# A two-layer attention stack on one core: the search for a selection threshold split between VectorE and GpSimd, the row maximum written negated, and the input turned in by token tiles

## The chip, the core and the metric

The kernel runs on one NeuronCore of a Trainium2 chip as one launch. The metric is the device time of that launch in microseconds (us). The core has TensorE (PE, matrix products and transposes), VectorE (DVE), ScalarE (ACT), GpSimd (POOL), and SyncE (SP), which here only issues DMAs. Each engine runs its own list of instructions in order, and engines wait for one another on semaphores.

## What is computed

Two layers are applied to 1024 prompt tokens and 64 sample tokens of width 1024. The even layer has window attention and a recurrent mixer, the odd layer has a differential attention (kind "C" in the kernel) and an attention over the 256 best keys of a separate index score (kind "D"). The threshold search of the change belongs to that selection:

```python
def dsa_attention(q, k, v, q_idx, k_idx, w_idx, q_pos):
    n_sel = min(TOPK_MAX, L // 4)              # 256
    ...
    score = jnp.einsum('bqhd,bsd->bqhs', qib, k_idx) * IDX_DIM ** -0.5
    index = jnp.einsum('bqhs,bqh->bqs', jax.nn.relu(score), wb) * IDX_HEADS ** -0.5
    index = jnp.where(allowed[None], index, -jnp.inf)
    top_val, top_idx = lax.top_k(index, n_sel)
    ks, vs = gather(k, top_idx), gather(v, top_idx)
    s = jnp.einsum('bqkgd,bqskd->bqkgs', qg, ks) * HEAD_DIM ** -0.5
    ...
    p = jax.nn.softmax(s, axis=-1)
...
def reference(...):
    for layer in range(DEPTH):                 # 2
        mix = even_mix(x @ w_in_even, ...) if layer % 2 == 0 else odd_mix(x @ w_in_odd, ...)
        x = layer_norm(ALPHA * x + mix @ w_out)
        x = layer_norm(ALPHA * x + jnp.square(jax.nn.relu(x @ w_up)) @ w_down)
```

## The kernel before

**Opening.** `start` loads the constants, all eight prompt tiles in one DMA, and the sample rows (L966 to L969). ScalarE issues 19 small DMAs of parameters (L976 to L990). TensorE waits for the whole prompt, turns each of the nine token tiles by eight transposes into PSUM (L1019, two buffers), and VectorE copies each into `m.x` (L1001). A block of the program ends when all engines have finished it. `project_even` then loads the first weights (L213), ScalarE copies each of eight rows of `m.x` to a rounded "high" part (L452), VectorE splits the first weight tile (L223, L225) and subtracts to make the "low" parts (L480), and TensorE multiplies each weight tile in three passes, low by high, high by low, high by high (L239). ScalarE empties each finished tile (L455), 20 tiles in all.

**Odd attention.** Query tiles of 128 tokens are handled one after another, each as a C tile and a D tile with four rounds each; a round serves two heads, h = 0 and h = 1. `nk` is the number of keys. In a round, for each head, TensorE makes the scores in PSUM (L2097 to L2106), VectorE takes the row maximum (`maximum`, L2214) and turns its sign (L2217), ScalarE takes exponentials with it as bias (L2197), TensorE turns the probabilities (L2123), ScalarE moves them (L2206), and TensorE multiplies by the values (L2139). `normalise` scales the output (L2229 to L2256). TensorE's list for a round is: turn h = 0, values h = 0, turn h = 1, scores of the next round, values h = 1. So the next scores follow the exponential of h = 1.

While the rounds of tiles D(qt - 1) and C(qt) run, VectorE also finds for the next D tile the 256th best index score of each row, bit by bit: 32 steps, four in each of the eight rounds (`select`). A step counts the keys at or above the bound over the whole index tile (L2374, which ends with a read of the accumulator), compares the count with the wanted one (L2390, one column), and flips bits of the bound (L2391, one column). `make_penalty` then turns the bound into a mask. This happens for seven index tiles: six of prompt queries, with 384 to 1024 keys in steps of 128, and one of the sample with 2112 keys. VectorE's list for a round i of a prompt tile is:

```python
for h in t.f.units[1:]:
    maximum(dve, t, i, h)            # h = 1 of this round
select(dve, t.topk, early)           # three steps
maximum(dve, *after, 0)              # h = 0 of the next round
normalise(dve, t, i)                 # waits for the values of this round
select(dve, t.topk, steps[len(early):])   # the fourth step
```

For the sample's C tile one head unit is used and the next maximum comes first; two steps stand before `normalise` and two behind it. GpSimd has no instruction in these rounds.

## Time and profile before

| what | value |
|---|---|
| time, median of 3 runs | 4016.97 us (4011.05 to 4019.09) |
| the profiled execution: its time, and the span of its instructions | 4016.99 us, 4015.2 us |
| mean granted TensorE clock | 0.917 |
| busy: PE, DVE, ACT, POOL | 87%, 48%, 22%, 3% of the span |
| the nine opening tiles, up to the first matmul of the even layer | 39.54 us |
| VectorE's counting instructions (L2374) | 231, together 265.4 us |

The profile is of one execution. Times in it are from the first instruction. A row of the timeline gives the start, the duration, the engine and line, what is written from what, its shape, and in brackets how long the engine had been idle and what ended that. Busy shares are averages over stages with different limits.

### The profile page before, as it was taken

What the parts mean: (1) busy time and instruction counts of PE and PEld (TensorE: products, weight loads), DVE (VectorE), ACT (ScalarE), POOL (GpSimd) and SP (SyncE); (2) the same over time, 40 slices, a digit from 0 to 9 for tenths busy, and PEclk for the clock granted to TensorE, in tenths of its full rate; (3) what the DMA queues carried; (4) which work ended last, traced back from release to release, by engine and by line L of the source; (5) the groups of instructions that cost most, each with busy time, mean ns of one, the idle gap of its engine ahead of it and who ended that gap; (6) DMA issues with size and microseconds to landing.
All of it is one profiled execution on the core that took longest, in us unless ns stands there. A gap on an engine that the chain in (4) does not pass through costs nothing. (4 is left out here: it accounts for less than half of the span.)

```text
span 4015.2 us, 61405 instructions
## 1 busy us (share of the span) xinstructions
PE 3484.3 (87%) x26603; PEld 3173.9 (79%) x26603; DVE 1923.4 (48%) x3293; ACT 890.8 (22%) x1664; POOL 109.8 (3%) x51
## 2 busy tenths in 40 slices
PE   7988579968999999989996777787866899999996
PEld 6987369858999999989994445554546799999996
DVE  4416776535423232353213788887746532323245
ACT  1006311120301010102004444444431210101011
POOL 0010000002000000020000000000001100000001
PEclk9999589979999999999995688998887899999998
DMA  3101000021111111113210000002211011111111
GB/s 102 47 21 45 6 4 4 5 73 37 37 43 48 43 43 46 45 37 99 82 27 18 1 1 1 1 1 53 63 45 42 27 48 43 43 48 43 43 48 45
DMA packets 245730, 151.05 MB, mean 38 GB/s; under 512 B 33701, under 2 KB 239930, under 8 KB 244698
## 3 DMA queue, kind: packets, MB, share of 16 engines
q1 hardware_dynamic: 244504, 146.92, 12.3%
q8 instruction: 216, 3.54, 0.4%
q14 instruction: 48, 0.39, 0.0%
q10 hardware_dynamic: 962, 0.20, 0.0%
HBM read 127.08 MB, written 19.79 MB: 37 GB/s over the span
## 5 line engine op out<-in xcount | busy, mean ns | idle before, releaser
L239 PE MATMUL psum<-rounded,rounded 128*128 128x364 f32 x13464 | 2271.9, 330 | 66.0 <-DVE rounded L320 31.0
L239 PEld LDWEIGHTS psum<-rounded,rounded 128*128 128x128 f32 x13464 | 2256.1, 189 | 76.0 <-issue 64.4
L786 ACT ACTIVATE arena<-psum 128x1092 f32<-128x1092 f32 x64 | 69.4, 1084 | 1194.0 <-PE psum L239 1194.0
L800 DVE CAST rounded<-arena 128x1092 fp32r<-128x1092 f32 x64 | 46.7, 730 | 529.2 <-ACT arena L789 529.2
L225 DVE TENSOR_TENSOR rounded<-arena,rounded 128x1024 fp32r<-128x1024 f32 x187 | 276.7, 1479 | 6.5
L1554 PE MATMUL psum<-arena 64*64 64x64 f32 x8160 | 256.9, 220 | 23.9 <-POOL arena L1738 12.5
L1554 PEld LDWEIGHTS psum<-arena 64*64 64x64 f32 x8160 | 246.3, 136 | 35.4 <-DVE arena L1691 18.4
L2374 DVE TENSOR_SCALAR_CACHE_REDUCE arena<-arena 128x384 f16<-128x384 f32 (+6 forms) x231 | 265.4, 1149 | 4.3
L2139 PE MATMUL psum<-arena 128*128 128x128 f32 (+2 forms) x1424 | 217.3, 301 | 52.1 <-ACT arena L2206 50.1
L2139 PEld LDWEIGHTS psum<-arena 128*128 128x128 f32 (+1 forms) x1424 | 193.5, 210 | 77.0 <-issue 42.7
L223 DVE CAST rounded<-arena 128x1024 fp32r<-128x1024 f32 x187 | 128.6, 688 | 243.5 <-PE psum L239 229.2
L813 DVE TENSOR_TENSOR arena<-arena,psum 128x1092 f32<-128x1092 f32 x48 | 62.1, 1293 | 369.2 <-PE psum L239 369.2
L2123 PE MATMUL psum<-arena 128*128 128x128 f32 (+1 forms) x712 | 130.4, 314 | 75.8 <-ACT arena L2197 74.9
L2097 PE MATMUL psum<-arena 64*128 64x512 f32 (+5 forms) x464 | 143.7, 655 | 52.5 <-ACT arena L2183 20.3
L2214 DVE TENSOR_REDUCE arena<-psum 128x1 f32<-128x128 f32 (+8 forms) x136 | 115.8, 851 | 144.6 <-PE psum L2106 87.0
L2197 ACT ACTIVATE arena<-psum,arena 128x128 f32<-128x128 f32 (+8 forms) x136 | 110.9, 816 | 276.7 <-DVE arena L2217 276.4
L2123 PEld LDWEIGHTS psum<-arena 128*128 128x128 f32 (+1 forms) x712 | 91.1, 159 | 95.5 <-ACT arena L2197 93.2
L2097 PEld LDWEIGHTS psum<-arena 64*128 64x128 f32 (+1 forms) x464 | 60.4, 239 | 112.0 <-issue 94.5
L2206 ACT ACTIVATE arena<-psum 128x512 f32<-128x512 f32 (+3 forms) x240 | 107.8, 480 | 90.3 <-PE psum L2123 89.1
L350 ACT ACTIVATE arena<-arena 128x1092 f32<-128x1092 f32 x32 | 35.9, 1120 | 357.9 <-DVE arena L694 183.3
L2312 PE MATMUL psum<-arena 128*128 128x512 f32 (+2 forms) x200 | 88.4, 607 | 12.7 <-ACT arena L2331 11.0
L1385 PE MATMUL psum<-arena 64*128 64x364 f32 (+1 forms) x96 | 54.1, 756 | 50.8 <-ACT arena L1414 18.7
(245 smaller groups left out, 2619.6 us busy)
## 6 DMA issues: line engine op xcount, KB each, us to landing
arena<-in_w_ff_up SPq DMA_DIRECT2D x128, 256.0 KB, 3.2
arena<-in_w_ff_down SPq DMA_DIRECT2D x128, 256.0 KB, 3.0
arena<-in_w_in_odd SPq DMA_DIRECT2D x44, 256.0 KB, 3.2
arena<-in_w_in_even SPq DMA_DIRECT2D x40, 256.0 KB, 3.4
x_kept<-arena SPq DMA_DIRECT2D x2, 4368.0 KB, 12.5
arena<-x_kept SPq DMA_DIRECT2D x2, 4368.0 KB, 13.4
arena<-in_x_prompt SPq DMA_DIRECT2D x1, 4096.0 KB, 18.0
arena<-in_cache_c_v SPq DMA_DIRECT2D x4, 1024.0 KB, 8.1
```

The costliest lines, as they stand in the source:

```text
L223: nc.vector.tensor_copy(rounded(m, high), low).then_inc(self.weights_high, 1)
L225: nc.vector.tensor_tensor(rounded(m, low), low, rounded(m, high), ALU.subtract).then_inc(self.weights_split, 1)
L239: last = nc.tensor.matmul(m.ps[:, out:out + TB], rounded(m, w)[:, k, :], rounded(m, x(k))[:, b * TB:(b + 1) * TB], start=(k == 0 and n == ...
L1554: last = nc.tensor.matmul(out[o:o + 64, h, :], tile(lhsT, t)[o:o + 64, h, :], tile(rhs, t)[o:o + 64, h, :], start=(i == 0), stop=(i == len ...
L2097: nc.tensor.matmul(out(h, b, n), lhsT, keys[rows, b:b + n], start=True, stop=False)
L2123: last = nc.tensor.transpose(bank(m, bank_of(t, local, i))[0:k, (kt - a) * 128:(kt - a) * 128 + 128], probs_of(t, i)[:, h * TP + kt * 128: ...
L2139: last = nc.tensor.matmul(bank(m, OUT_BANK)[:, at:at + width], pt[0:k, h * 8 + kt, :], v, start=(kt == 0), stop=(kt == t.groups[-1][1] - 1))
L2197: nc.scalar.activation(probs_of(t, i)[:, h * TP:h * TP + t.nk], m.ps[:, h * 1024:h * 1024 + t.nk], ACT.Exp, bias=low[:, h:h + 1], accum_ou ...
L2206: last = nc.scalar.activation(pt[:, h * 8 + a:h * 8 + full, :], src[:, 0:full - a, :], ACT.Copy)
L2214: nc.vector.tensor_reduce(top[:, h:h + 1], m.ps[:, h * 1024:h * 1024 + t.nk], AX.X, ALU.max)\
L2312: nc.tensor.matmul(bank(m, c % 4)[:, 0:n], queries_i[:, s, :], keys[:, b:b + n], start=True, stop=True).then_inc(index_made, 1)
L2374: tested_by(dve, nc.vector.tensor_scalar(ranks_of(t), index[:, 0:t.nk], than, 0.0, op, ALU.add, accum_out=counted))
```

## The change

Three things change.

The opening: the prompt comes in as one DMA for each token tile, in four groups with semaphores of their own; only the 128 columns of the identity are loaded ahead of it, the other constants behind the first four weight tiles, whose loads move into `start`. ScalarE copies each turned tile from PSUM straight to the rounded high part, VectorE subtracts that from PSUM to the low part, so that `m.x` is not written whole until `join` adds the two parts. PSUM has four buffers in place of two. The first weight tile is split in `start`. Five of ScalarE's small DMAs are issued behind the fourth token tile.

The maximum: the reduction writes the negated maximum, and the instruction that turned the sign is gone.

The search: of each step VectorE keeps the count. The comparison and the new bound are computed on GpSimd, by arithmetic on the two 16-bit halves of the bound, and VectorE waits for GpSimd before the next count. The four steps of a round are placed one behind the maximum of h = 1, one behind the next maximum of h = 0, one inside `normalise`, and one behind it.

```diff
 def join(m, pool, joined):
-    high = m.high.rearrange("p (k t) -> p k t", k=8)
+    high, low = rounded(m, m.high.rearrange("p (k t) -> p k t", k=8)), rounded(m, m.x)
+    whole = m.nc.alloc_sbuf_tensor_at("x_joined", [128, 8 * T], F32, offset=m.arena_at + 4 * m.x_at)
+    m.x_whole = whole[:, :]
     for k in range(8):
-        m.nc.gpsimd.tensor_tensor(m.x[:, k, :], rounded(m, m.x[:, k, :]), rounded(m, high[:, k, :]), ALU.add)\
+        m.nc.gpsimd.tensor_tensor(whole[:, k * T:k * T + T], low[:, k, :], high[:, k, :], ALU.add)\
             .then_inc(joined, 1)
...
+def even_loads(m, u, slot):
+    w = weight_view(m.io["w_in_even"][0])
+    tile = EVEN_TILES[u]
+    if tile < 4:
+        return grouped_columns(slot, w, 0, tile)
+    at = {16: 512, 17: 640, 18: 2304, 19: 2432}.get(tile, 256 + 128 * tile)
+    return halves(slot, w[:, :, at:at + 128])
...
@@ project_even @@
-            for u in range(tiles):
-                ring.load(sp, 0, u, True, lambda slot: loads(u, slot))
+            for u in range(SLOTS, tiles):
+                ring.load(sp, 0, u, True, lambda slot: even_loads(m, u, slot))
+            sp.wait_ge(m.consts_loaded, 16)
             sp.wait_ge(last_moved, 1)
...
-                ready = (lambda k: pe.wait_ge(ring.x_split, ring.operands + k + 1)) if u == 0 else None
-                ring.multiply(pe, 0, u, lambda k: high[:, k, :], lambda k: m.x[:, k, :], ready)
+                if u == 0:
+                    pe.wait_ge(ring.x_split, ring.operands + 8)
+                ring.multiply(pe, 0, u, lambda k: high[:, k, :], lambda k: low[:, k, :])
...
-            for k in range(8):
-                nc.scalar.activation(rounded(m, high[:, k, :]), m.x[:, k, :], ACT.Copy).then_inc(ring.x_high, 1)
...
-                ring.split(dve, 0, 0, u, True)
-                if u == 0:
-                    for k in range(8):
-                        dve.wait_ge(ring.x_high, ring.operands + k + 1)
-                        nc.vector.tensor_tensor(rounded(m, m.x[:, k, :]), m.x[:, k, :], rounded(m, high[:, k, :]),
-                                                ALU.subtract).then_inc(ring.x_split, 1)
+                if u:
+                    ring.split(dve, 0, 0, u, True)
...
@@ start @@
+    groups = [range(0, 1), range(1, 3), range(3, 6), range(6, 9)]
+    tokens = [nc.alloc_semaphore(f"tokens_loaded{g}") for g in range(len(groups))]
...
-            sp.dma_start(m.const, io["consts"][:, 0:m.nconst]).then_inc(consts, 16)
-            sp.dma_start(natural[:, 0:8, :], io["x_prompt"][0].rearrange("(t p) d -> p t d", p=128))\
-              .then_inc(prompt, 16)
-            sp.dma_start(natural[0:TS, 8, :], io["x_sample"][0]).then_inc(sample, 16)
+            sp.dma_start(m.const[:, 0:128], io["consts"][:, 0:128]).then_inc(tokens[0], 16)
+            for g, held in enumerate(groups):
+                for t in held:
+                    if t < 8:
+                        sp.dma_start(natural[:, t, :], io["x_prompt"][0, t * 128:t * 128 + 128])\
+                          .then_inc(tokens[g], 16)
+            sp.dma_start(natural[0:TS, 8, :], io["x_sample"][0]).then_inc(tokens[3], 16)
+            for u in range(SLOTS):
+                ring.load(sp, 0, u, True, lambda slot: even_loads(m, u, slot))
+            sp.dma_start(m.const[:, 128:], io["consts"][:, 128:m.nconst]).then_inc(consts, 16)
...
-            act.dma_start(m.sink, io["sink_a"].partition_broadcast(128).rearrange("p a h -> p (a h)"))\
...
+            nc.scalar.activation(m.om[:, 7:8], m.om[:, 7:8], ACT.Copy)
+            for t in range(9):
+                n = 128 if t < 8 else TS + T - TE
+                act.wait_ge(turned, t + 1)
+                nc.scalar.activation(high[:, :, t * 128:t * 128 + n],
+                                     m.ps[:, (t % 4) * 1024:(t % 4) * 1024 + 1024]
+                                     .rearrange("p (k t) -> p k t", k=8)[:, :, 0:n], ACT.Copy).then_inc(raised, 1)
+                if t == 3:
+                    act.dma_start(m.sink, io["sink_a"].partition_broadcast(128).rearrange("p a h -> p (a h)"))\
+                       .then_inc(sinks, 16)
+                    for v, name in enumerate(("lam_q1_c", "lam_k1_c", "lam_q2_c", "lam_k2_c")):
...
+        @block.gpsimd
+        def _(pool):
+            nc.gpsimd.memset(natural[TS:TS + T - TE, 8, :], 0.0).then_inc(padded, 1)
...
-                n = 128 if t < 8 else TS
-                dve.wait_ge(turned, t + 1)
-                nc.vector.tensor_copy(m.x[:, :, t * 128:t * 128 + n],
...
+                if t == 8:
+                    ring.split(dve, 0, 0, 0, True)
+                dve.wait_ge(raised, t + 1)
+                nc.vector.tensor_tensor(low[:, :, cols], m.ps[:, (t % 4) * 1024:(t % 4) * 1024 + 1024]
+                                        .rearrange("p (k t) -> p k t", k=8)[:, :, 0:n], high[:, :, cols], ALU.subtract)\
+                    .then_inc(moved, 1)
+            dve.wait_ge(moved, 9)
+            nc.vector.memset(m.om[:, 6:7], 0.0).then_inc(ring.x_high, 8)
+            nc.vector.memset(m.om[:, 7:8], 0.0).then_inc(ring.x_split, 8)
...
-            pe.wait_ge(consts, 16)
-            pe.wait_ge(prompt, 16)
+                for g, held in enumerate(groups):
+                    if t == held[0]:
+                        pe.wait_ge(tokens[g], 16 * max(2, len(held)))
...
-                if t >= 2:
-                    pe.wait_ge(moved, t - 1)
+                if t >= 4:
+                    pe.wait_ge(moved, t - 3)
...
@@ odd_attention @@
-        nc.vector.tensor_reduce(top[:, h:h + 1], m.ps[:, h * 1024:h * 1024 + t.nk], AX.X, ALU.max)\
-            .then_inc(*t.f.V[h].step("max"))
-        dve.wait_ge(t.f.V[h].sem, t.f.V[h].done(r, "max"))
-        nc.vector.tensor_scalar(low[:, h:h + 1], top[:, h:h + 1], -1.0, None, ALU.mult)\
+        nc.vector.tensor_reduce(low[:, h:h + 1], m.ps[:, h * 1024:h * 1024 + t.nk], AX.X, ALU.max, negate=True)\
             .then_inc(*t.f.V[h].step("low"))
...
-    def normalise(dve, t, i):
+    def normalise(dve, t, i, between):
...
+        between()
         dve.wait_ge(N.sem, N.done(r, "lam"))
         dve.wait_ge(t.f.O[last].sem, t.f.O[last].done(r, "out"))
...
-            bit = 1 << (31 - n)
-            count_above(dve, t, bound, ALU.is_ge)
-            tested_by(dve, nc.vector.tensor_scalar(too_high, counted, wanted, float(bit), ALU.is_lt, ALU.mult))
-            tested_by(dve, nc.vector.scalar_tensor_tensor(out=bound_bits, in0=too_high, scalar=bit >> 1, in1=bound_bits,
-                                                          op0=ALU.bitwise_xor, op1=ALU.bitwise_xor))
+            if n > 1:
+                dve.wait_ge(bound_moved, 31 * t.number + n - 1)
+            nc.vector.tensor_scalar(ranks_of(t), index[:, 0:t.nk], bound, 0.0, ALU.is_ge, ALU.add,
+                                    accum_out=counted).then_inc(counted_on, 1)
+
+    def move_bound(pool, t):
+        for n in range(1, 32):
+            bit, done = 1 << (31 - n), 31 * t.number + n
+            pool.wait_ge(counted_on, done)
+            nc.gpsimd.tensor_scalar(too_high, counted, wanted, -float(bit if n > 15 else bit >> 16), ALU.is_lt, ALU.mult)\
+                .then_inc(compared, 1)
+            pool.wait_ge(compared, done)
+            half, part = (bit >> 1, bound_low) if n > 15 else (bit >> 17, bound_high)
+            if n == 15:
+                nc.gpsimd.memset(bound_low, 1 << 15)
+            nc.gpsimd.tensor_scalar(part, part, too_high, float(half), ALU.add, ALU.add).then_inc(bound_moved, 1)
...
     def make_penalty(dve, t):
+        dve.wait_ge(bound_moved, 31 * t.number + 31)
...
                     first = EACH * (i + (4 if t.kind == "C" else 0))
                     steps = range(first, first + (EACH if t.topk else 0))
-                    early = steps[:-1] if len(t.f.units) > 1 else steps[:2]
                     for h in t.f.units[1:]:
                         maximum(dve, t, i, h)
                     if t.sample and after:
                         maximum(dve, *after, 0)
-                    select(dve, t.topk, early)
+                    select(dve, t.topk, steps[0:1])
                     if after and not t.sample:
                         maximum(dve, *after, 0)
-                    normalise(dve, t, i)
-                    select(dve, t.topk, steps[len(early):])
+                    select(dve, t.topk, steps[1:2])
+                    normalise(dve, t, i, lambda: select(dve, t.topk, steps[2:3]))
+                    select(dve, t.topk, steps[3:4])
...
+        @block.gpsimd
+        def _(pool):
+            for before, _ in runs:
+                if before and before != "cache":
+                    move_bound(pool, before)
```

## Rows read from the trace of the kernel before

**Rows 1.** Timeline of the opening: start, duration, engine, line.

```profile
7.43 0.45 ACTq L989 DMA_DIRECT2D arena<-in_lam_q_c  x1
...
19.36 4.35 PE L1019 MATMUL psum<-arena 128*128 128x128 f32 x24 [19.36 <-DMA arena<-in_x_prompt]
...
38.11 9.73 DVE L480 TENSOR_TENSOR rounded<-arena,rounded 128x1092 fp32r<-128x1092 f32 x8
...
39.54 50.69 PE L239 MATMUL psum<-rounded,rounded 128*128 128x364 f32 x294 [8.57 <-DVE rounded L480]
...
53.23 1.08 ACT L455 ACTIVATE arena<-psum 128x1092 f32<-128x1092 f32 x1 [11.55 <-PE psum L239]
...
65.24 1.08 ACT L455 ACTIVATE arena<-psum 128x1092 f32<-128x1092 f32 x1 [10.93 <-PE psum L239]
```

**Rows 2.** DMA issues in the first 120 us: size of each, us to landing.

```profile
arena<-in_w_in_even SPq DMA_DIRECT2D x20, 256.0 KB, 3.5
...
arena<-in_consts SPq DMA_DIRECT2D x1, 1289.5 KB, 5.8
```

**Rows 3.** Windows: stretch, length, busy us of PE, PEld, DVE, ACT, POOL, clock.

```profile
2198.00:2749.00 551.00, 420.56 (x2248) 277.07 (x2246) 461.59 (x1306) 258.91 (x623) 0.00 (x0) 0.86 0.03 6
...
2786.00:2842.50 56.50, 45.79 (x244) 35.35 (x244) 53.74 (x93) 20.04 (x40) 0.00 (x0) 0.75 0.00 1
```

**Rows 4.** Timeline of VectorE in one round, 896 keys, index tile of 1024.

```profile
2672.14 1.09 DVE L2214 TENSOR_REDUCE arena<-psum 128x1 f32<-128x896 f32 x1 [1.37 <-PE psum L2106]
2673.26 0.15 DVE L2217 TENSOR_SCALAR arena<-arena 128x1 f32<-128x1 f32 x1
...
2674.51 0.48 DVE L2241 TENSOR_SCALAR arena<-psum,arena 128x64 f32<-128x64 f32 x2 [0.88 <-PE psum L2139]
2674.91 1.27 DVE L2374 TENSOR_SCALAR_CACHE_REDUCE arena<-arena 128x1024 f16<-128x1024 f32 x1
...
2676.66 1.09 DVE L2214 TENSOR_REDUCE arena<-psum 128x1 f32<-128x896 f32 x1
...
2683.15 1.09 DVE L2214 TENSOR_REDUCE arena<-psum 128x1 f32<-128x896 f32 x1
```

**Rows 5.** Timeline of ScalarE and TensorE in the same round.

```profile
2673.45 1.01 ACT L2197 ACTIVATE arena<-psum,arena 128x896 f32<-128x896 f32 x1 [5.00 <-DVE arena L2217]
...
2677.98 1.01 ACT L2197 ACTIVATE arena<-psum,arena 128x896 f32<-128x896 f32 x1 [1.71 <-DVE arena L2217]
...
2680.04 1.77 PE L2097 MATMUL psum<-arena 64*128 64x512 f32 x8
...
2682.52 0.22 PE L2106 MATMUL psum<-arena 128*128 128x128 bf16 x1
```

**Rows 6.** Timeline of VectorE's maxima in one round, 256 keys, index tile of 384.

```profile
2208.62 0.42 DVE L2214 TENSOR_REDUCE arena<-psum 128x1 f32<-128x256 f32 x1
...
2211.28 0.42 DVE L2214 TENSOR_REDUCE arena<-psum 128x1 f32<-128x256 f32 x1
...
2215.15 0.42 DVE L2214 TENSOR_REDUCE arena<-psum 128x1 f32<-128x256 f32 x1
```

**Rows 7.** Groups by line and shape: count, busy us, mean ns, idle before.

```profile
L2374 DVE TENSOR_SCALAR_CACHE_REDUCE arena<-arena 128x2112 f16<-128x2112 f32 x33 | 79.4, 2406 | 0.6
...
L2374 DVE TENSOR_SCALAR_CACHE_REDUCE arena<-arena 128x384 f16<-128x384 f32 x33 | 20.0, 606 | 0.6
```

**Rows 8.** Timeline of VectorE's maxima with the index tile of the sample.

```profile
2808.49 1.23 DVE L2214 TENSOR_REDUCE arena<-psum 128x1 f32<-128x1024 f32 x1
...
2813.43 1.22 DVE L2214 TENSOR_REDUCE arena<-psum 128x1 f32<-128x1024 f32 x1
...
2823.45 1.23 DVE L2214 TENSOR_REDUCE arena<-psum 128x1 f32<-128x1024 f32 x1
```

**Rows 9.** Groups of GpSimd by line and shape, whole span.

```profile
L1738 POOL MEMSET arena<- 128x256 f32 x1 | 0.3, 312 | 228.6 <-POOLq L1368 228.6
...
L2761 POOL MEMSET const-float32-0.0<- 128x1 f32 x1 | 0.1, 99 | 0.2 <-issue 0.2
```

More of the change, by code:

```diff
@@ L10 @@
 BF16 = mybir.dt.bfloat16
-I32 = mybir.dt.int32
+U16 = mybir.dt.uint16
 ALU = mybir.AluOpType
@@ L169, in rounded @@
 def rounded(m, ap):
+    if ap.dtype == F32R:
+        return ap
     size, over = math.prod(ap.shape[1:]), (m.arena_at // 4 + ap.offset) % 8
@@ L941, in vector, with start @@
             low(7)
-def start(m):
+def start(m, ring):
     nc, io = m.nc, m.io
+    high = rounded(m, m.high.rearrange("p (k t) -> p k t", k=8))
+    low = rounded(m, m.x)
     natural = m.arena[:, m.work:m.work + 9 * D].rearrange("p (t d) -> p t d", t=9)
     rows = m.arena[:, m.work + 9 * D:m.work + 9 * D + 128]
-    consts = nc.alloc_semaphore("consts_loaded")
+    consts = m.consts_loaded = nc.alloc_semaphore("consts_loaded")
     params = nc.alloc_semaphore("params_loaded")
-    prompt = nc.alloc_semaphore("prompt_loaded")
-    sample = nc.alloc_semaphore("sample_loaded")
+    groups = [range(0, 1), range(1, 3), range(3, 6), range(6, 9)]
+    tokens = [nc.alloc_semaphore(f"tokens_loaded{g}") for g in range(len(groups))]
+    padded = nc.alloc_semaphore("tokens_padded")
     sinks = m.sinks_loaded = nc.alloc_semaphore("sinks_loaded")
@@ L1008, in _ @@
         def _(pe):
-            pe.wait_ge(consts, 16)
-            pe.wait_ge(prompt, 16)
             for t in range(9):
-                n = 128 if t < 8 else TS
+                n = 128 if t < 8 else TS + T - TE
+                for g, held in enumerate(groups):
+                    if t == held[0]:
+                        pe.wait_ge(tokens[g], 16 * max(2, len(held)))
                 if t == 8:
-                    pe.wait_ge(sample, 16)
-                if t >= 2:
-                    pe.wait_ge(moved, t - 1)
+                    pe.wait_ge(padded, 1)
+                if t >= 4:
+                    pe.wait_ge(moved, t - 3)
                 for k in range(8):
-                    at = (t % 2) * 1024 + k * 128
+                    at = (t % 4) * 1024 + k * 128
                     last = nc.tensor.transpose(m.ps[:, at:at + n], natural[0:n, t, k * 128:(k + 1) * 128],
@@ L1938, in odd_attention @@
     total = small[:, 32:48].rearrange("p (s c) -> p s c", s=2)
-    top = small[:, 48:50]
     counted, sign, wanted, bound = (small[:, n:n + 1] for n in range(52, 56))
-    bound_bits, too_high = bound.bitcast(I32), small[:, 56:57].bitcast(I32)
+    too_high = small[:, 56:57]
+    bound_low, bound_high = (bound.bitcast(U16)[:, n:n + 1] for n in range(2))
     PT_BANK, TURN_BANK, OUT_BANK = 5, 4, 7
@@ L1950, in __init__ @@
             self.units, self.rounds = units, 0
-            self.V = {h: Steps(nc, f"{name}_dve{h}", ["max", "low"]) for h in units}
+            self.V = {h: Steps(nc, f"{name}_dve{h}", ["low"]) for h in units}
             self.N = Steps(nc, f"{name}_norm", ["inv", "lam", "part", "norm"])
@@ L1960, in odd_attention @@
     tested = nc.alloc_semaphore("bound_tested")
+    counted_on, compared, bound_moved = (nc.alloc_semaphore(f"keys_{n}") for n in ("counted", "compared", "bound_moved"))
     rows_loaded = [nc.alloc_semaphore(f"cache_rows_loaded{n}") for n in range(2)]
@@ L2706, in build @@
     m.work = after_x
-    start(m)
     m.p = m.arena[:, after_x:after_x + 21 * T].rearrange("p (k t) -> p k t", k=21)
-    m.work = after_x + 21 * T
-    m.ring, m.high = m.work, m.arena[:, columns - 8 * T:columns]
+    m.ring, m.high = after_x + 21 * T, m.arena[:, columns - 8 * T:columns]
     assert m.ring + RING <= columns - 8 * T
-    project_even(m)
+    ring = m.linears.begin(m.ring, 2, len(EVEN_TILES), len(EVEN_TILES))
+    start(m, ring)
+    m.work = m.ring
+    project_even(m, ring)
     window_attention(m)
```

28 lines of the change are left out of this document (10 added, 18 removed).

## Prediction

> **What bounds the kernel now.** I read the busy shares first. TensorE is busy 87% of the span, and most of the span is plain matrix work that the change does not touch, so it can only act in two stretches: the first 40 us, and the odd attention. For these I read the timeline engine by engine.
>
> In the opening TensorE does nothing until the whole prompt has landed, at 19.36 us; turning, copying and splitting follow one after another, and the first real product starts at 39.54 us. The first weight tile is finished at 53.23 us, the second 12.0 us later [rows 1]; the first took 13.7 us because VectorE's eight subtractions (1.22 us each) fed it. Here everything is a chain, so a shorter chain is a shorter kernel.
>
> In the odd attention the windows show VectorE busy 461.6 of 551 us over the six prompt index tiles, more than TensorE's 420.6 [rows 3]. One would say VectorE is the bound and any work taken from it is won. The order of one round says something else [rows 4, 5]. Call the two maxima of a cycle M0 (h = 0, taken when the new scores are there) and M1 (h = 1). From M0 to M1 VectorE does: maximum, sign, `normalise` (which waits for the values until 2674.51), one step of the search; 2676.66 - 2672.14 = 4.52 us. From M1 to the next M0 it is the other engines' turn: ScalarE's exponential at 2677.98, the transposes, the scores from 2680.04; those of h = 0 are ready at 2682.74, and M0 follows at 2683.15: 6.49 us. ScalarE's exponential had waited 1.71 us for VectorE. So the cycle is one closed chain, M0 - VectorE - M1 - ScalarE - TensorE - M0. The three steps that stand behind M1 run in the shadow of ScalarE and TensorE and nearly fill it; only the step between M0 and M1 lies on the chain. In the smallest tile the same two parts are 2.66 and 3.87 us [rows 6].
>
> **The change, part by part.**
>
> *Order of the steps.* Behind M1 one step stays. Between M0 and M1 there are now three. This is a move of two counts from the shadow onto the chain, and I think it decides. A count takes 0.61 us at 384 keys [rows 7] and 1.27 at 1024 [rows 4]; with about 0.05 for the accumulator read and the issue, c = 0.65 to 1.32.
>
> *The step itself.* VectorE's share of a step was 1.75 us (2674.91 to 2676.66) [rows 4], so the two one-column instructions cost 0.45 of it; that is saved. In its place comes a round trip R to GpSimd: three handovers and two one-column instructions in series. A handover from VectorE to ScalarE is 0.04 us here (2673.41 to 2673.45) [rows 4, 5]. GpSimd's nearest rows are a fill of one column, 0.10 us, and one of 256 columns, 0.31 us [rows 9]; no row shows it comparing with operands read from memory. The lower bound is R = 0.15 + 2 x 0.10 = 0.35, the upper 0.15 + 2 x 0.31 = 0.77. I take 0.25 for each, nearer the upper end since each reads two operands where a fill reads none: R = 0.65. Cover for R is M0 between the first and second step, M1 between the fourth and the next first. Between the second and third stand only the reciprocal and a short fill, between the third and fourth the rest of `normalise` (0.4 us in a D round), so there R is seen nearly whole.
>
> The GPSIMD Engine Reference of the Trainium skill (§ 3.1, Elementwise) puts two software dispatch hops before each GpSimd instruction and gives 156 ns for VectorE's one. By an estimate of two such hops an instruction, R would be 0.15 + 2 x 0.31 = 0.77 and the sum below some 7 us higher; the 0.10 us fill, which passes the same hops, speaks for less, and no row here prices a compare.
>
> *Sum for a round.* Large tile: M0 to M1 becomes 1.12 (maximum) + 3 x 1.32 + 2 x 0.65 = 6.38, against 4.52: +1.86. The wait for the values is swallowed. M1 to M0 loses the sign instruction (0.15) and what VectorE was late, 0.3 (2682.74 to 2683.15 less a handover): -0.45. Net +1.4, or +1.7 in a round like the one before this, where M0 itself waited 1.37 us and VectorE was not late. Small tile: 0.46 + 3 x 0.65 + 1.3 = 3.71 against 2.66, +1.05, less 0.25: +0.8. Over the tiles I take +1.25 for each of six full rounds (three D, three C): 6 x 6 x 1.25 = 45 us. The last C round of a tile has the longer M0 to M1, mean +1.45, and behind it no scores: 6 x 1.45 = 9; its own steps change 0.45 for a bare R and come out even. From D to C ScalarE's list holds a move of outputs that waits for `normalise`, which now comes two counts later, and the next exponential of h = 1 stands behind it: 0.8 more, 6 times, 5 us. Together +59.
>
> *The sample's index tile.* Counts take 2.41 us [rows 7], c = 2.46. Here VectorE was the bound: M0 to M1 4.94, M1 to M0 10.02 [rows 8], the latter filled by 1.4 + 3 x 2.9. Afterwards M0 to M1 is 1.26 + 3 x 2.46 + 1.3 = 9.94, and M1 to M0 falls to what ScalarE and TensorE need: between the 6.49 of the large round and 10.02. The clock in this stretch is 0.75 [rows 3], so I take 9. A round is 18.9 against 15.0 (bounds 16.4 and 20): two rounds +8, the last M0 to M1 +4.6, the first round, where only one step stands before M0, -2. Sum +10. In the sample's C rounds VectorE is not the bound (it sits idle before each maximum); its tail of eight steps changes 0.45 for R, about even.
>
> *Negated maximum.* In rounds without search it takes 0.15 us off the chain twice a round: 3 us in all. In the others it is counted above.
>
> *Clock.* The odd attention ran at 0.86 of the clock, the sample's part, where TensorE waits longest for VectorE, at 0.75 [rows 3]. The new rounds look like the latter. If all fell to 0.75, the 3.5 us of transposes and scores on each cycle would grow by 15%, 0.5 us, over 42 cycles 22 us. Bounds 0 and 22; I take 10.
>
> *Opening.* From [rows 2], 1289.5 KB land in 5.8 us and 256 KB in 3.5, so a further KB costs 2.3 / 1033.5 us. The 4416 KB of identity, prompt and sample would be there at 0.75 (issue) + 3.5 + 9.3 = 13.5 us; scaled from the arrival at 19.36 of the 5400 KB of before, 16. I take 15 for the last group. Behind it, by the durations of [rows 1]: eight transposes 1.4, ScalarE's copy 1.05, two subtractions 2.4, the split of the first weight tile (two instructions on 1024 columns) 1.95, the half tile 0.7, and 0.9 allowed for markers, parameters and the change of block: 23.4. Ahead of it, ScalarE issues five DMAs behind the fourth tile, 0.45 each [rows 1], which hold up its fifth copy by up to 2.3 us; VectorE, waiting for that copy, is the queue that passes it on. First product at 25 instead of 39.54. The first tile then needs 12.0 us with warm TensorE, 13.7 if it starts at half clock again: -14, bounds -10 and -18. GpSimd's fill of the padding, the table load of ScalarE, and the constants that land late are hidden: by the loading, by the parameter DMAs, and by the 20 weight tiles before the first reader. If the weights were not in by the split, each us late would be a us on the chain.
>
> **Sum.** 59 + 10 - 3 + 10 - 14 = +62. The profiled execution took 4016.99 us, its span 4015.2, the rest lies around it; the median shown is 4016.97, so the sum is made against either: 4079 us.
>
> **Rivals.**
>
> 1. *VectorE is the bound after all* and what it is rid of is won: faster. For it: 84% busy, and in most rounds M0 starts less than 0.1 us after VectorE's last step. Then a round gains 4 x 0.45 + 2 x 0.11 = 2.0 less two exposed waits of 0.35: 1.3 us. 42 rounds -55, sample -6, opening -14: 3942. It decides if M1 may come 2 us later without moving the next scores. Against it: ScalarE's wait for M1 and the scores that end within 0.4 us of M0. Chance 0.13.
> 2. *The trip to GpSimd is long*, 1.3 us or more. Then the first and fourth gap fail too. Each 0.1 us of R costs 0.2 in a D round (18 and the sample) and 0.1 to 0.2 in a C round (24): 7 to 8.5 us. At R = 1.3 that is +50: 4129, and with the clock's upper end 4141. Against it: the 0.10 us fill. Chance 0.19.
> 3. *The two cancel*: M0 to M1 is also filled by ScalarE's own branch (exponential of h = 0, transposes, move), so that part of the counts is hidden; with R = 0.35 (-20), clock 0, opening -18, and half of the added counts hidden (-30): 4079 - 20 - 10 - 4 - 30 = 4015. Against it: ScalarE was already waiting for M1. Chance 0.04.
>
> **Numbers.** The forecast, slower by the order, has 0.64 and its own range 4040 to 4120: R from 0.35 to 0.77 gives -20 to +8, clock -10 to +12, the sample -6 to +4, the opening 4 either way, and the mean per round is uncertain by 0.3 (12 us). What a measurement can tell from no change is 0.2%, 8 us. Faster: rival 1 and a little of rival 3, 0.15. Same: 0.04. Slower: 0.81. The range that leaves out 2 in 10 goes from 4015, where rival 3 ends, to 4165, rival 2 with R = 1.6.
>
> **What would show it.** M0 to M1 near 6.4 us with 896 keys and 3.7 with 256; behind M1 VectorE idle until the scores; ScalarE's idle time in front of the exponentials up; the gap between a count's end and the next count next to `normalise` gives R. The first product near 25 us. The prediction is wrong if M1 to M0 shrinks by as much as M0 to M1 grows, or if R is above 1 us.

## The result, and the profile after

The changed kernel takes 4093.9 us (median; 4092.7 to 4097.1), the kernel before 4014.1 beside it: 1.0199 times as long, interval 1.0181 to 1.0217, or +80 us. The forecast was 4079, slower by the order of the steps. That mechanism is what happened; the term for TensorE's clock was too small, and other terms came out near their sums partly because errors in them cancelled.

The opening, in the timeline of the changed kernel (start, duration, engine, line), beside [rows 1]:

```profile
15.22 0.45 ACTq L1010 DMA_DIRECT2D arena<-in_lam_k_c  x1
15.72 4.42 ACT L1003 ACTIVATE rounded<-psum 128x1024 fp32r<-128x1024 f32 x5 [1.32 <-PE psum L1050]
...
16.56 2.46 PE L1050 MATMUL psum<-arena 128*128 128x128 f32 x24 [1.48 <-DMA arena<-in_x_sample]
...
24.82 17.48 PE L241 MATMUL psum<-rounded,rounded 128*128 128x364 f32 x90 [4.11 <-PEq L968]
...
39.32 1.08 ACT L458 ACTIVATE arena<-psum 128x1092 f32<-128x1092 f32 x1 [19.18 <-PE psum L241]
```

The last tokens were there at 16.56 us (estimate 15), the first product started at 24.82 (25), and the first weight tile was finished at 39.32 instead of 53.23: 13.9 us earlier. ScalarE's fifth copy (L1003) starts after 1.32 us without work: its row names TensorE, but the last of ScalarE's own five DMA issues (L1010) ends at 15.67, just ahead of it.

One round, as in [rows 4]: the timeline of VectorE with 896 keys and an index tile of 1024.

```profile
2719.86 1.09 DVE L2247 TENSOR_REDUCE arena<-psum 128x1 f32<-128x896 f32 x1 [6.57 <-PE psum L2139]
2720.87 1.27 DVE L2421 TENSOR_SCALAR_CACHE_REDUCE arena<-arena 128x1024 f16<-128x1024 f32 x1
2722.07 0.08 DVE L2421 DVE_READ_ACCUMULATOR arena<-arena 128x1 f32 x1
...
2722.99 1.28 DVE L2421 TENSOR_SCALAR_CACHE_REDUCE arena<-arena 128x1024 f16<-128x1024 f32 x1 [0.63 <-POOL arena L2435]
...
2725.11 1.28 DVE L2421 TENSOR_SCALAR_CACHE_REDUCE arena<-arena 128x1024 f16<-128x1024 f32 x1 [0.45 <-POOL arena L2435]
2726.31 0.08 DVE L2421 DVE_READ_ACCUMULATOR arena<-arena 128x1 f32 x1
2726.31 1.09 DVE L2247 TENSOR_REDUCE arena<-psum 128x1 f32<-128x896 f32 x1
2727.32 1.27 DVE L2421 TENSOR_SCALAR_CACHE_REDUCE arena<-arena 128x1024 f16<-128x1024 f32 x1
...
2734.39 1.09 DVE L2247 TENSOR_REDUCE arena<-psum 128x1 f32<-128x896 f32 x1 [5.80 <-PE psum L2139]
```

GpSimd in the same round, behind the first of these counts:

```profile
2722.24 0.31 POOL L2429 TENSOR_SCALAR arena<-arena 128x1 f32<-128x1 f32 x1 [8.14 <-DVE arena L2421]
2722.64 0.31 POOL L2435 TENSOR_SCALAR arena<-arena 128x1 uint16<-128x1 uint16 x1
```

From M0 (L2247 at 2719.86) to M1 (2726.31) there are three counts now and 6.45 us pass, forecast 6.38, before 4.52. From M1 to the next M0 it is 8.08 us, forecast 6.04, before 6.49. In this last stretch VectorE stands idle for 5.80 us until the scores come (L2139). It has less to do than before, and the round is 3.5 us longer than that of [rows 4]. The trip to GpSimd can be read off: count read at 2722.15, GpSimd from 2722.24 to 2722.55 and 2722.64 to 2722.95, next count at 2722.99. R = 0.84 us.

TensorE in the same round, beside [rows 5]:

```profile
2724.72 1.83 PE L2172 MATMUL psum<-arena 128*128 128x64 f32 x14 [1.58 <-DVE arena L2272]
2728.58 1.75 PE L2156 MATMUL psum<-arena 128*128 128x128 f32 x7 [2.03 <-ACT arena L2230]
2730.27 3.17 PE L2130 MATMUL psum<-arena 64*128 64x512 f32 x8
```

It stands 1.58 us in front of the values, waiting for `normalise` of the round before (L2272), and 2.03 us in front of the transposes. Then the eight score products take 3.17 us instead of the 1.77 in [rows 5]. The window over them shows a mean granted clock of 0.55: nearly all of them ran at the lower of TensorE's two clocks, 1.2 GHz instead of 2.4.

```profile
2730.27:2733.44 3.17, 3.17 (x10) 1.25 (x10) 0.00 (x0) 0.55 (x2) 0.00 (x0) 0.55 0.00 0
```

Such slow products are not new. In the kernel before, the round just in front of that of [rows 4] has them too:

```profile
2666.78 1.09 PE L2123 MATMUL psum<-arena 128*128 128x128 f32 x7 [1.35 <-ACT arena L2197]
2667.80 3.31 PE L2097 MATMUL psum<-arena 64*128 64x512 f32 x8
```

That round took 12.36 us from M0 to M0 (2659.78 to 2672.14) and the next, at full clock, 11.01, so the changed round of 14.53 us is 2.2 us longer than a slow one of before and 3.5 longer than a fast one. What changed is how many are slow. The six prompt tiles have 25 groups of eight score products; before, 7 of them took at least 1.4 times the shortest of their size, now 14.

The windows over the six prompt index tiles and that of the sample (length, busy us of PE, PEld, DVE, ACT, POOL, granted clock). The first is to be read beside the first of [rows 3]; the second covers all rounds of the sample's tile, while that of [rows 3] covers only their first part:

```profile
2181.50:2813.40 631.90, 458.17 (x2247) 302.34 (x2246) 371.60 (x837) 258.80 (x623) 114.49 (x378) 0.79 0.02 5
2849.00:3014.40 165.40, 111.23 (x585) 82.72 (x584) 112.37 (x116) 55.14 (x122) 19.08 (x63) 0.77 0.21 66
```

VectorE is busy 371.6 us where it was 461.6, the stretch is 81 us longer than in [rows 3], and the clock went from 0.86 to 0.79; TensorE needs 458.2 busy us for work that took 420.6.

The searches of the six prompt tiles, each from the multiplication by the sign to its penalty, sum to 556.7 us against 471.5: +85.3. The sample's is 165.5 against 154.9: +10.6. The opening gives 13.9 back, and the 26 maxima in front of the first search tile 5.0. Together that is +77; the two profiled executions differ by 76 us (4092.7 and 4017.0), the medians by 80.

### The profile page after: what moved, and what is told of

It is laid out like the page before. It is cut to its first block and busy times, and to the rows that moved or that the text cites. A ratio compares the mean times of both kernels' runs of the same rounds, so it can differ in the third digit from the quotient of the medians.

```text
span 4090.7 us, 61198 instructions
## 1 busy us (share of the span) xinstructions
PE 3525.6 (86%) x26603; PEld 3203.4 (78%) x26603; DVE 1804.9 (44%) x2716; ACT 890.2 (22%) x1666; POOL 243.7 (6%) x493
## 5 line engine op out<-in xcount | busy, mean ns | idle before, releaser
L2172 PE MATMUL psum<-arena 128*128 128x128 f32 (+2 forms) x1424 | 233.5, 316 | 92.9 <-DVE arena L2272 40.2
L2172 PEld LDWEIGHTS psum<-arena 128*128 128x128 f32 (+1 forms) x1424 | 207.9, 224 | 119.1 <-DVE arena L2272 43.7
L2421 DVE TENSOR_SCALAR_CACHE_REDUCE arena<-arena 128x384 f16<-128x384 f32 (+6 forms) x217 | 250.2, 1153 | 67.3 <-POOL arena L2435 66.6
L2247 DVE TENSOR_REDUCE arena<-psum 128x1 f32<-128x128 f32 (+8 forms) x136 | 115.0, 849 | 302.3 <-PE psum L2139 247.0
L2130 PE MATMUL psum<-arena 64*128 64x512 f32 (+5 forms) x464 | 154.1, 704 | 50.2 <-ACT arena L2216 20.5
L2156 PEld LDWEIGHTS psum<-arena 128*128 128x128 f32 (+1 forms) x712 | 98.2, 168 | 97.2 <-ACT arena L2230 94.5
L2429 POOL TENSOR_SCALAR arena<-arena 128x1 f32<-128x1 f32 x217 | 66.8, 308 | 747.4 <-DVE arena L2421 747.4
```

The lines of the kernel that those rows point to most:

```text
L2130: nc.tensor.matmul(out(h, b, n), lhsT, keys[rows, b:b + n], start=True, stop=False)
L2156: last = nc.tensor.transpose(bank(m, bank_of(t, local, i))[0:k, (kt - a) * 128:(kt - a) * 128 + 128], probs_of(t, i)[:, h * TP + kt * 128: ...
L2172: last = nc.tensor.matmul(bank(m, OUT_BANK)[:, at:at + width], pt[0:k, h * 8 + kt, :], v, start=(kt == 0), stop=(kt == t.groups[-1][1] - 1))
L2247: nc.vector.tensor_reduce(low[:, h:h + 1], m.ps[:, h * 1024:h * 1024 + t.nk], AX.X, ALU.max, negate=True)\
L2421: nc.vector.tensor_scalar(ranks_of(t), index[:, 0:t.nk], bound, 0.0, ALU.is_ge, ALU.add, accum_out=counted).then_inc(counted_on, 1)
```

## The experiments

In the edits, s0 to s3 are the four steps of a round. Times are medians, each beside runs of the kernel before on the same chip (4017.6 to 4018.9 there). The changed kernel had 4014.1 beside it, so a difference from its 4093.9 is uncertain by some 4 us. "Six tiles" is the sum as above: 471.5 us before, 556.7 in the changed kernel.

**Old places, GpSimd kept.**

```diff
-                    select(dve, t.topk, steps[0:1])
+                    a, b, c = (2, 2, 2) if t.sample else (3, 3, 3)
+                    select(dve, t.topk, steps[0:a])
                     if after and not t.sample:
                         maximum(dve, *after, 0)
-                    select(dve, t.topk, steps[1:2])
-                    normalise(dve, t, i, lambda: select(dve, t.topk, steps[2:3]))
-                    select(dve, t.topk, steps[3:4])
+                    select(dve, t.topk, steps[a:b])
+                    normalise(dve, t, i, lambda: select(dve, t.topk, steps[b:c]))
+                    select(dve, t.topk, steps[c:])
```

So three steps stand behind M1 and one behind `normalise`; for the sample's own tile it is two and two.

> The changed kernel with the comparison still on GpSimd, but the four steps of a round in the old places: three behind M1, one behind `normalise` (the sample: two and two). Order theory (two counts moved onto the stretch from M0 to M1 set the loss): with 896 keys M0 to M1 falls from 6.45 to 4.52 - 0.15 (sign) - 0.45 (the two small VectorE instructions) = 3.9 us, M1 to M0 is 1.12 + 3 x 1.32 + 2 x 0.84 = 6.8 us, a round 10.7 against 15 in the changed kernel and 11.0 before; the granted clock comes back to about 0.915; the time is 3975 to 3995 us. Trip theory (the 0.84 us to GpSimd and back is what costs): two trips of a round still stand open, so at least half of the loss stays: 4040 us or more.

Measured: 3969.7 us, 0.9873 of before (0.9854 to 0.9892). It is 124 us faster than the changed kernel with nothing moved but the places, and faster than before. Six tiles: 445.7. VectorE with 896 keys and an index tile of 896:

```profile
2568.62 1.09 DVE L2247 TENSOR_REDUCE arena<-psum 128x1 f32<-128x896 f32 x1
2569.63 1.14 DVE L2421 TENSOR_SCALAR_CACHE_REDUCE arena<-arena 128x896 f16<-128x896 f32 x1
...
2571.61 1.15 DVE L2421 TENSOR_SCALAR_CACHE_REDUCE arena<-arena 128x896 f16<-128x896 f32 x1 [0.83 <-POOL arena L2435]
...
2573.60 1.15 DVE L2421 TENSOR_SCALAR_CACHE_REDUCE arena<-arena 128x896 f16<-128x896 f32 x1 [0.83 <-POOL arena L2435]
...
2574.67 1.09 DVE L2247 TENSOR_REDUCE arena<-psum 128x1 f32<-128x896 f32 x1
```

The last scores for the second M0, on TensorE:

```profile
2573.91 0.22 PE L2139 MATMUL psum<-arena 128*128 128x128 bf16 x1
```

Two trips stand fully open here (0.83 each). They lie behind M1, where TensorE and ScalarE work at the same time: the scores are there at 2574.13 and VectorE is ready at 2574.67, so the two trips together make M0 only some 0.5 us late. They are not free (the mix below gets 13 to 20 us from shortening them), but half of the loss does not stay: the trip theory falls.

**New places, comparison back on VectorE.** `select` is that of the kernel before; `move_bound` and its waits are gone.

> The changed kernel with the comparison and the update back on VectorE; the places of the steps stay spread, one each behind M1, M0, inside and behind `normalise`. Order theory: with 896 keys M0 to M1 is 1.12 + 3 x 1.75 + 0.4 = 6.8 us, no shorter than the 6.45 of the changed kernel, and the time is 4085 to 4115 us. Trip theory: three trips of 0.84 become 0.45 each, the time falls by 7 to 8.5 us per 0.1 us of trip, to 4060 us or less.

Measured: 4129.9 us, 1.0281 (1.0262 to 1.0300). Six tiles: 598.4. M0 to M1 is 6.9 us in the tile of 1024, as the order theory had it. With the places of the changed kernel, taking the trip away makes it 36 us slower still, 15 us above that theory's range: the granted clock of this stretch is 0.75, lower again than the 0.79 of the changed kernel. Three steps between M0 and M1 cost even more when VectorE does them whole. GpSimd is a gain in this change, and the places are the loss: +151 us with VectorE's comparison (4130 against 3979 below), +124 with GpSimd's.

**One count moved instead of two.** `steps[0:2]` behind M1, `steps[2:3]` behind M0, `steps[3:4]` behind `normalise`; the sample's own tile keeps the places of the changed kernel.

> Comparison on GpSimd; two steps behind M1, one between M0 and `normalise`, one behind `normalise` (the sample one, one and two): one count of a round stands where the changed kernel has it, the other two as before. Order theory: M0 to M1 grows by one count and at most one open trip, while M1 to M0 can shrink by no more than 0.5 us, where the scores come: 0.6 to 1.0 us a round, 25 to 45 us more than the 3970 with none moved: 3995 to 4015 us; with the second one the loss grows faster, since M1 to M0 then has nothing left to give. If each moved count costs the same: 4032 us. If VectorE's sum of work is the bound, 3970 us.

Measured: 3980.2 us, 0.9905 (0.9891 to 0.9919): 10 us more than with none moved (the intervals of the two ratios just touch), less than the order theory's 25 to 45. By the times alone that is hardly clear of the bound theory's nothing; the rounds decide it. VectorE's maxima in a C round with 896 keys:

```profile
2569.20 1.09 DVE L2247 TENSOR_REDUCE arena<-psum 128x1 f32<-128x896 f32 x1 [1.40 <-PE psum L2139]
...
2573.43 1.08 DVE L2247 TENSOR_REDUCE arena<-psum 128x1 f32<-128x896 f32 x1
...
2578.96 1.09 DVE L2247 TENSOR_REDUCE arena<-psum 128x1 f32<-128x896 f32 x1 [1.40 <-PE psum L2139]
```

M0 to M1 grew by 0.9 us (3.33 to 4.23), M1 to M0 shrank by 0.52 (6.05 to 5.53): +0.4 a round, or 14 over 36. And 5.53 is the floor: the 1.40 us of waiting is for the scores. The second moved count finds nothing left to take from M1 to M0; with it the time goes up by another 114 us, to that of the changed kernel.

**One more GpSimd instruction in each trip.**

```diff
             nc.gpsimd.tensor_scalar(too_high, counted, wanted, ..., ALU.is_lt, ALU.mult)\
                 .then_inc(compared, 1)
-            pool.wait_ge(compared, done)
+            pool.wait_ge(compared, 2 * done - 1)
+            nc.gpsimd.tensor_scalar(too_high, too_high, 1.0, 0.0, ALU.mult, ALU.add).then_inc(compared, 1)
+            pool.wait_ge(compared, 2 * done)
```

> The changed kernel with one more GpSimd instruction of the same kind in series between the comparison and the update (too_high times 1, plus 0), which makes each trip 0.31 to 0.40 us longer. By the prediction's price of 7 to 8.5 us for each 0.1 us of trip: 22 to 34 us, 4116 to 4128 us. If the trips were hidden and only the order counted: under 8 us. If the trip were the greater part of the loss of 80 us, its 0.84 us would have to be worth more than 40 us, so 0.35 us more than 17 us.

Measured: 4128.5 us, 1.0273 (1.0254 to 1.0292): +34.6. The trip grew by only 0.28 us, 0.19 for the instruction and 0.09 for its handover:

```profile
2738.21 0.31 POOL L2429 TENSOR_SCALAR arena<-arena 128x1 f32<-128x1 f32 x1 [1.42 <-DVE arena L2421]
2738.61 0.19 POOL L2432 TENSOR_SCALAR arena<-arena 128x1 f32<-128x1 f32 x1
2738.89 0.30 POOL L2437 TENSOR_SCALAR arena<-arena 128x1 uint16<-128x1 uint16 x1
```

So 0.1 us of trip costs about 12 us in the new places, against the forecast's 7 to 8.5. A part of what a longer M0 to M1 costs is indirect: the granted clock of the stretch fell once more, from 0.79 to 0.76.

**The clock held up by work for nothing.** Transposes of the identity into a bank that is free, in TensorE's idle times: in the rounds with search, but not in the first round of each C and D tile nor in the sample's own tile.

```diff
+    def fill(pe, t, times):
     ...
+        for _ in range(times):
+            nc.tensor.transpose(bank(m, TURN_BANK)[:, 0:128], m.c("ident"), m.c("ident"))
+
     def unit_tensor(pe, t, i, h, after):
     ...
+        busy = t.topk and not t.sample and not (isinstance(i, int) and i == 0)
+        if busy and h == 1:
+            fill(pe, t, 8)
         pe.wait_ge(t.f.E[h].sem, t.f.E[h].done(r, "exp"))
     ...
+        if busy and h == 0:
+            fill(pe, t, 8)
         if h == 0 and not (isinstance(i, int) and r == 0):
             pe.wait_ge(t.f.N.sem, t.f.N.rounds(r))
```

> The changed kernel with 16 more transposes of the identity on TensorE (128x128, into a bank that nothing reads) in each round with search: eight ahead of the wait for the normalised values, eight ahead of the wait for the second exponential. They fill about 1.1 us of idle times of 1.6 and 2.0 us at full clock, so nothing is delayed by them where the clock is full. If the lower granted clock (0.79 over the six tiles, against 0.86 before) is a part of the loss: the clock rises, M1 to M0 with 896 keys falls from 7.5 to 8.9 us to near 6.2, and the time falls by 15 to 35 us, to 4060 to 4079 us. If the clock costs nothing on the chain: 4090 to 4100 us, or more if the transposes delay the values.

Measured: 4047.0 us, 1.0072 (1.0058 to 1.0087): 47 us less than the changed kernel, more than I expected. Six tiles: 518.6. The window over them:

```profile
2180.00:2772.50 592.50, 464.37 (x2822) 331.49 (x2822) 371.13 (x837) 257.87 (x622) 115.40 (x378) 0.91 0.03 6
```

Two maxima in it, M1 and the next M0 (896 keys, index tile of 1024):

```profile
2677.83 1.08 DVE L2258 TENSOR_REDUCE arena<-psum 128x1 f32<-128x896 f32 x1
...
2683.75 1.09 DVE L2258 TENSOR_REDUCE arena<-psum 128x1 f32<-128x896 f32 x1 [3.63 <-PE psum L2139]
```

TensorE between them:

```profile
2680.11 0.98 PE L2156 MATMUL psum<-arena 128*128 128x128 f32 x7 [1.22 <-ACT arena L2241]
2681.02 1.77 PE L2130 MATMUL psum<-arena 64*128 64x512 f32 x8
```

TensorE was given 575 more instructions, and for all that is busy only 6 us longer, since each product runs at a higher clock: 0.91 instead of 0.79. The scores take 1.77 us again instead of 3.17, and M1 to M0 is 5.92 instead of 8.08; M0 to M1 stays at 6.46. Of the 25 groups of score products, one is still slow, by the measure of above, where 14 were. The changed kernel shows the same by itself. VectorE's maxima in neighbouring C rounds of it:

```profile
2640.14 1.09 DVE L2247 TENSOR_REDUCE arena<-psum 128x1 f32<-128x896 f32 x1
...
2645.68 1.09 DVE L2247 TENSOR_REDUCE arena<-psum 128x1 f32<-128x896 f32 x1 [3.39 <-PE psum L2139]
...
2651.73 1.09 DVE L2247 TENSOR_REDUCE arena<-psum 128x1 f32<-128x896 f32 x1
...
2659.18 1.09 DVE L2247 TENSOR_REDUCE arena<-psum 128x1 f32<-128x896 f32 x1 [5.30 <-PE psum L2139]
```

M1 to M0 is 5.54 us in the first and 7.45 in the second, at the same work. The windows over the two stretches show the granted clock, 1.00 and 0.58:

```profile
2640.14:2645.68 5.54, 3.90 (x25) 2.24 (x24) 2.15 (x5) 2.78 (x6) 1.23 (x4) 1.00 0.01 3
2651.73:2659.18 7.45, 6.75 (x27) 4.18 (x26) 2.15 (x5) 2.89 (x6) 1.23 (x4) 0.58 0.00 0
```

**The same in the kernel before** (`fill` with eight, ahead of the second exponential).

> The kernel before with eight more transposes of the identity on TensorE ahead of the wait for the second exponential in each round with search, in an idle time of 1.35 us. It tells how much of its own time the clock (0.86 over the six tiles) costs: the scores there are done 0.4 us before VectorE, so if M1 to M0 is VectorE's, little, 0 to 12 us less than before (4007 to 4019 us), and then some 40 of the 47 us that the same work won in the changed kernel are a loss that the change brought. If both kernels pay the same for the clock: about 45 us less, 3970 us.

Measured: 4007.0 us, 0.9973 (0.9963 to 0.9984): 11 us less. Six tiles: 459.7, clock 0.91. So filling the idle times wins 11 us in the kernel before and 47 in the changed one: by the medians 36 of the 80 us, by the six tiles of the profiled executions (556.7 - 518.6) - (471.5 - 459.7) = 26 us, come from a clock that the change itself lowered. At the same clock of 0.91 the six tiles of the two differ by 518.6 - 459.7 = 58.9 us, where the forecast had 59 for the order with its trip. So close a match is partly luck: the profiled execution of the changed kernel with transposes (4053.3) lies 6 us above the median of its runs, that of the kernel before with transposes (4000.8) 6 us below. If those 12 us fell in the six tiles, the price is nearer 46.

**The opening alone, and the opening with the negated maximum.** Comparison on VectorE, old places; the first also keeps maximum and sign as two instructions.

> The kernel before with only the new opening (maximum and its sign as two instructions, comparison on VectorE, old places). If the opening's 14 us reach the end: 4000 us, and the negated maximum is worth the 21 us from there to the run with both (3979). If the negated maximum is worth only the 0.15 us of the sign instruction, twice in each of 42 rounds and once or twice in the others, about 15 us, the opening must have brought 24 and this run takes about 3993 us. If the opening's gain is given back later, 4010 us or more.

> Comparison on VectorE and the old places: of the change only the opening and the negated maximum are left. By the sum of the prediction: 4014 - 14 (opening) - 3 (rounds without search) - up to 36 x 0.2 (the sign instruction in the rounds with search) = 3990 to 3997 us. If the opening's 14 us are given back later (odd attention at a lower clock, later weights), 4005 us or more.

Measured: 4007.3 us, 0.9973 (0.9964 to 0.9982), for the opening alone; 3978.8, 0.9901 (0.9884 to 0.9919), for both. The opening is worth 11 us (7 to 14). The negated maximum is worth 28, more than I had allowed. The maxima and the exponentials show a part of it; with the opening and the negated maximum, VectorE's M1 in a D round with 896 keys:

```profile
2634.61 1.09 DVE L2245 TENSOR_REDUCE arena<-psum 128x1 f32<-128x896 f32 x1
```

ScalarE behind it:

```profile
2635.74 1.01 ACT L2228 ACTIVATE arena<-psum,arena 128x896 f32<-128x896 f32 x1 [1.71 <-DVE arena L2245]
```

From the end of the maximum to the exponential it is 2635.74 - 2635.70 = 0.04 us; in [rows 4, 5] it was 2673.45 - 2673.23 = 0.22. If each of the 136 maxima of the kernel took these 0.18 us off the chain, that would be 24 of the 28. The traces do not show it so: between the two runs the six tiles differ by 11.2 us (471.8 and 460.6), unevenly from tile to tile, for 84 maxima, and the five stretches between them with the one in front of the sample's tile by 9.0, for 12 maxima. What makes up the rest is open.

**A mix.** Old places; s0 and s1, which another count follows at once, compare on VectorE; s2 and s3, which a maximum follows, on GpSimd. Shortened:

```diff
+def away(n):                               # step n of 32 goes to GpSimd
+    return n % EACH >= 2
 def select(dve, t, steps):
     ...
+    if n > 1 and away(n - 1):
+        dve.wait_ge(bound_moved, trips(t.number, n))
+    if not away(n):
+        ...                                # count, compare and flip as in the kernel before
+        continue
```

> Old places (three steps behind M1, one behind `normalise`) with the comparison on GpSimd only where a maximum follows the count (third and fourth step of a round) and on VectorE for the first and second. In the run with the old places and GpSimd throughout, the two open trips of 0.83 us made M0 come 0.5 us after its scores with 896 keys. VectorE's own comparison takes 0.45 to 0.5 there, so VectorE is 0.7 us earlier and TensorE's scores set M0: 0.5 us less for each of some 36 rounds by the order theory, 18 us from 3970: 3950 to 3960 us. If the shadow behind M1 does not matter, 3970 us.

Measured: 3948.9 us, 0.9831 (0.9816 to 0.9846). Six tiles: 432.7. About as expected, it is 20 us less than with GpSimd throughout, 13 of them in the six tiles. The trip costs little where a maximum covers it (over the six tiles VectorE waits 10.8 us for GpSimd), and VectorE's own 0.45 us is shorter than a trip where nothing does.

**The mix with four transposes** ahead of the second exponential.

> The fastest version so far (old places, comparison on GpSimd for the third and fourth step alone, 3949 us) with four more transposes of the identity on TensorE ahead of the wait for the second exponential, in an idle time of 0.6 us. Its rounds that run at half clock take 6.9 us from M1 to M0 against 5.3 at full clock with 768 keys, and the granted clock of the six tiles is 0.89. If the transposes keep the clock up there: 5 to 20 us less, 3930 to 3944 us. If TensorE's idle times are already too short to matter, or the transposes delay the scores by what they win: 3945 to 3955 us.

Measured: 3942.8 us, 0.9813 (0.9799 to 0.9826). The intervals of this run and the last overlap: whether the transposes still help there is not settled.

## Why the prediction came out as it did

*The closed chain* was right, and it decided. The same three parts with other places for the steps go from 4094 to 3970 us. The stretch from M0 to M1 came out at 6.45 us against 6.38 (small tile 3.80 against 3.71, sample 9.98 against 9.94). That it came so near is luck in part. With the measured trip the forecast's own terms give 1.12 + 3 x 1.32 + 2 x 0.84 = 6.76. In the round shown above the maximum takes 1.01 us until the next instruction starts (2719.86 to 2720.87) and not 1.12, and the three counts take 1.28, 1.28 and 1.20 and not 1.32, since an instruction that need not wait for the one before starts ahead of its end (2720.87 lies ahead of 2719.86 + 1.09): 1.01 + 1.28 + 0.84 + 1.28 + 0.84 + 1.20 = 6.45. The order with its trip, at equal clock, cost 46 to 59 us against 59.

*M1 to M0* was put at 6.04. At full clock it is 5.92 in the large D round and 5.54 in a C round, where TensorE and ScalarE alone set it; in the changed kernel it is 7.1 to 8.9 in nearly all rounds with 896 keys, for the clock.

*The clock* was the mis-sized term. I took 10 us, bounds 0 and 22. It cost 26 to 36 by the two runs with filled idle times. I had named the cause, but I applied the slower clock of the sample's stretch, 0.75 [rows 3], as a mean over 3.5 us of products. What happened is that the products on the chain, transposes and scores, run almost wholly at half clock in many more rounds than before: 3.17 us for 1.77, and 1.75 for 0.98. The price could be read before the change: in the round in front of that of [rows 4] the scores took 3.31 us at a granted clock of 0.53. I had seen that M0 waited 1.37 us there, and took it for a round in which VectorE is not late, without asking what held up the scores. The slow products stand behind TensorE's idle times. In the round of [rows 5], before the change, TensorE had waited

```profile
2679.13 0.98 PE L2123 MATMUL psum<-arena 128*128 128x128 f32 x7 [1.35 <-ACT arena L2197]
```

1.35 us in front of the transposes and 0.45 in front of the values; afterwards it is 2.03 and 1.58. Which idle time is enough is not shown: the same 1.35 us stood in front of the slow round before it, and in the changed kernel's full-clock stretch from 2640.14 TensorE had waited 1.65 us in front of the transposes, in the slow one from 2651.73 only 0.70.

*The trip* was mis-sized too: R = 0.84, against 0.65 and an upper bound of 0.77 (which by the forecast's own price is 8 to 10 us above the sum, not 7). Both instructions take the 0.31 us of the upper bound and each handover into GpSimd 0.09. By the forecast's own price that is 13 to 16 us more; in the stretch from M0 to M1 it is taken back by the maximum and the counts, which I had put 0.31 us too long. The split of R rests on GpSimd's own records, which are rough; R itself is read from VectorE's. The GPSIMD Engine Reference of the Trainium skill (§ 3.1, Elementwise) led to an estimate of R = 0.77 by its two dispatch hops. The measured 0.84 is nearer to that than to my choice. That the hops set the price is not shown: a fill takes 0.10 us [rows 9] and an instruction with two constants 0.19, and only those with an operand read from memory take 0.31.

*The negated maximum* was undersized: 0.15 us for each sign instruction and 3 us outside the search, where instruction and handover together are 0.18 us at a maximum, and the run measured 28 us in all, of which the maxima explain at most 24.

*The opening* came out as forecast, 24.82 us for 25 and -13.9 at the first weight tile for -14, again with two errors that cancelled: the last tokens came 1.6 us later than estimated, and the way from them to the first product took 8.3 us instead of 10. The first tile then took 14.5 us (24.82 to 39.32), not 12.0 to 13.7, though all its operands were there. So VectorE's subtractions, to which I had put down the 13.7 of before, are not what makes the first tile long; in both kernels its first 2.5 us ran at a granted clock of 0.50 (windows 24.82:27.30 and, before, 39.50:42.00). Of the 14 us, 11 (7 to 14) reach the end.

*The rivals.* That VectorE is the bound (3942) is refuted: it is rid of 90 us in the six tiles and they take 85 longer. The long trip (R of 1.3 or more) did not happen. The two did not cancel. (The chances of the forecast and of the long trip add up to 0.83 for slower; 0.81 was written.) One thing of the first rival is true in the old places: there VectorE sets M0, so taking work from it pays: 3949 us with the mix against 3979 with the whole comparison on VectorE.

Not tried: the spread places for the sample's tile alone, whose +10 is read from the trace only, and the opening with its five late DMAs elsewhere.

## What to carry to other kernels

Before spreading steps evenly over a round, find the closed chain, and ask of each gap who is waiting for whom: a gap in which the next engine is late anyway takes a step for little up to its floor, and one step past the floor costs its whole length (here +10 us for the first count moved and +114 for the second, of which 67 are left when TensorE's idle times are filled). A stall that reaches TensorE can be paid a second time, in the clock of the products right behind it, so work out their price at half clock too, and count in the trace of before how many run so already. Work sent to a slow helper belongs where another instruction of the sender covers the round trip.

## What the runs showed of the hardware

Sixteen useless transposes a round made the changed kernel 47 us faster, by raising the granted clock of the six tiles from 0.79 to 0.91. A one-column GpSimd comparison with an operand read from memory takes 0.31 us (308 ns, mean of 217), an addition of such an operand to 16-bit data the same (306 ns), and a multiplication and addition with two constants 0.19 us (190 ns); a one-column fill takes 0.10 [rows 9]. A handover from VectorE to GpSimd is 0.09 us, between two dependent GpSimd instructions 0.09, and back 0.04.
